# Three buffer sets instead of two in a prefix phase, and a weight load moved behind it

### What is the reference?

```python
def token_mixer(h, w_in, ...):
    z = h @ w_in                                   # h = rms_norm(x, n_pre_mix)
    zu, zv, xr, gr = jnp.split(z, [512, 1024, 1536], axis=-1)
    y_g = gmlp_group(zu, zv, ln_v_g, ln_v_b, w_s, b_s)
    y_r = rglru_group(xr, gr, conv_w, conv_b, w_a, b_a, w_x, b_x, lam)
    y = jnp.concatenate([rms_norm(y_g, g_out_gmlp), rms_norm(y_r, g_out_lru)], axis=-1)
    return y @ w_out

def rglru_group(xr, gr, ...):
    xc = causal_dwconv(xr, conv_w, conv_b)         # 4 taps
    r = sigmoid(xc @ blockdiag(w_a) + b_a)
    i = sigmoid(xc @ blockdiag(w_x) + b_x)
    log_a = -8.0 * r * softplus(-lam)
    a = exp(log_a)
    bterm = sqrt(-expm1(2.0 * log_a)) * (i * xc)
    h = associative_scan(a, bterm)                 # h[t] = a[t] * h[t-1] + bterm[t]
    return gelu(gr) * h

h = x + rms_norm(token_mixer(rms_norm(x, ...)), ...)
h = h + rms_norm(mem_cross_attention(rms_norm(h, ...), rms_norm(mem, ...)), ...)
h = h + rms_norm(swiglu(rms_norm(h, ...)), ...)
```

### What was edited?

A third prefix set, S2, is made between S0 and S1, and the prefix tiles take S0, S2, S1 in turn, with up to three tiles being recorded at a time. To find room, the prefix sets lose their own ta and tm: these are now the two halves of xt, the tile that x is loaded into. The sets now begin at R0, where w_in lies, so S0 covers the region of w_in. The 512 columns of w_in that the prefix needs are loaded into a tile of their own, w_xr, and all four quarters of w_in are loaded after the prefix (in the order 0, 3, 1, 2). The four quarters share one byte range, so each waits for the one before it.

```diff
--- before.py
+++ after.py
@@ -428,15 +428,16 @@
             S.thi4, S.thr4 = alias(xn_off, [4, N], F32), alias(sq_off, [4, N], F32)
             S.B_thi4 = [[S.B_xn[2 * c], S.B_xn[2 * c + 1]] for c in range(4)]
             S.B_thr4 = [[S.B_sq[2 * c], S.B_sq[2 * c + 1]] for c in range(4)]
-            tm_, S.B_tm4, _ = allocb([4, N], F32, 4, "tm")
-            S.tm4 = [tm_[:, c, :] for c in range(4)]
             xcb_, S.B_xcb4, _ = allocb([4, N], BF16, 4, "xcb")
             S.xcb4 = [xcb_[:, c, :] for c in range(4)]
             if kind == "P":
-                ta_, bta_, _ = allocb([4, N], F32, 4, "ta")
-                S.ta4 = [ta_[:, c, :] for c in range(4)]
-                S.B_ta4 = [[b_] for b_ in bta_]
+                S.ta4 = [S.xt[:, c, :] for c in range(4)]
+                S.B_ta4 = [[S.B_xt[c]] for c in range(4)]
+                S.tm4 = [S.xt[:, 4 + c, :] for c in range(4)]
+                S.B_tm4 = [S.B_xt[4 + c] for c in range(4)]
             else:
+                tm_, S.B_tm4, _ = allocb([4, N], F32, 4, "tm")
+                S.tm4 = [tm_[:, c, :] for c in range(4)]
                 S.gu, S.B_gu, _ = allocb([4, N], F32, 4, "gu")
                 S.ggr, S.B_ggr, _ = allocb([4, N], F32, 4, "ggr")
                 S.gv, S.B_gv, gv_off = allocb([S.NC, 512], F32, S.NC, "gv")
@@ -459,8 +460,18 @@
         win_rng = B_win1[0].rng
         B_win = [Buf("w_in%d" % j, rng=win_rng) for j in range(4)]
         W_BASE = ar.off
+        ar.off = R0
         S0 = make_set("p0", NT, "P", xrhP[0][:, :, 0:NT + 4], xrh_bufs(0, 0, NT + 4, "xrhp0"))
+        S2 = make_set("p2", NT, "P")
         S1 = make_set("p1", NT, "P", xrhP[1][:, :, 0:NT + 4], xrh_bufs(1, 0, NT + 4, "xrhp1"))
+        x2_off = ar.off
+        xrh2 = ar.alloc([4, XW], F32, "xrh2")
+        S2.xrh = xrh2[:, :, 0:NT + 4]
+        S2.B_xrh = [Buf("xrhp2%d" % c, rng=(x2_off + c * XW * 4, x2_off + (c * XW + NT + 4) * 4)) for c in range(4)]
+        w_xr, bwx_, _ = allocb([KC, 512], BF16, 1, "w_xr")
+        B_wxr = bwx_[0]
+        PS = [S0, S2, S1]
+        P_END = ar.off
         ar.off = W_BASE
         set_off = []
         MS = []
@@ -470,6 +481,7 @@
             ii, c0, c1 = xv[i]
             MS.append(make_set("m%d" % i, NM, "M", xrhP[ii][:, :, c0:c1], xrh_bufs(ii, c0, c1, "xrhm%d" % i)))
         set_off.append(ar.off)
+        assert ar.off >= P_END, (ar.off, P_END)
         w_out, bwo_, _ = allocb([KC, D], BF16, 1, "w_out")
         B_wout = bwo_[0]
         assert ar.off <= TOTAL
@@ -597,7 +609,8 @@
         kb.op(pool, lambda e: e.memset(state, 0.0), writes=B_state)
         kb.op(pool, lambda e: e.memset(xrhP[0], 0.0), writes=S0.B_xrh)
         kb.op(pool, lambda e: e.memset(xrhP[1], 0.0), writes=S1.B_xrh)
-        wload(w_in[:, :, 1024:1536], w_in_d[:, 1024:1536], [B_win[2]])
+        kb.op(pool, lambda e: e.memset(xrh2, 0.0), writes=S2.B_xrh)
+        wload(w_xr, w_in_d[:, 1024:1536], [B_wxr])
         tC, tD = S0.ta4[2], S0.ta4[3]
         kb.dma(sp, lambda e: e.dma_start(out=tC, in_=wab_d), writes=S0.B_ta4[2])
         kb.dma(sp, lambda e: e.dma_start(out=tD, in_=wxb_d), writes=S0.B_ta4[3])
@@ -618,12 +631,17 @@
         CL = 0.9999999
         LNH = -0.6931471805599453
 
-        def xr_proj(S, Snext):
+        def xr_proj(S, Snext, compact=False):
             N = S.N
             for c in range(4):
                 ps, pb = bank()
-                mm_group(ps[:, 0:N], [(w_in[:, k, 1024 + c * 128:1024 + (c + 1) * 128], S.xn[:, k, :]) for k in range(KC)],
-                         [B_win[2]] + S.B_xn, [pb])
+                if compact:
+                    prs = [(w_xr[:, k, c * 128:(c + 1) * 128], S.xn[:, k, :]) for k in range(KC)]
+                    wb_ = B_wxr
+                else:
+                    prs = [(w_in[:, k, 1024 + c * 128:1024 + (c + 1) * 128], S.xn[:, k, :]) for k in range(KC)]
+                    wb_ = B_win[2]
+                mm_group(ps[:, 0:N], prs, [wb_] + S.B_xn, [pb])
                 A(S.xrh[:, c, 3:3 + N], ps[:, 0:N], AF.Copy, [pb], [S.B_xrh[c]])
                 if Snext is not S:
                     A(Snext.xrh[:, c, 0:3], S.xrh[:, c, N:N + 3], AF.Copy, [S.B_xrh[c]], [Snext.B_xrh[c]])
@@ -724,13 +742,13 @@
                         gens.remove((tt, g))
 
         def p_tile(t):
-            S = S0 if t % 2 == 0 else S1
+            S = PS[t % 3]
             last = (t == N_PRE - 1)
-            Sn = S if last else (S1 if t % 2 == 0 else S0)
+            Sn = S if last else PS[(t + 1) % 3]
             load_x(t * NT, S)
             yield
             yield from premix(S)
-            yield from xr_proj(S, Sn)
+            yield from xr_proj(S, Sn, compact=True)
             yield from lru_conv(S, last)
             yield from lru_gates(S)
             yield from lru_b1(S)
@@ -739,13 +757,12 @@
 
         def p_hook(nxt):
             if nxt == 2:
-                wload(w_in[:, :, 0:512], w_in_d[:, 0:512], [B_win[0]])
-                wload(w_in[:, :, 512:1024], w_in_d[:, 512:1024], [B_win[1]])
-                wload(w_in[:, :, 1536:2048], w_in_d[:, 1536:2048], [B_win[3]])
                 wload(w_out, w_out_d, [B_wout])
                 kb.dma(sp, lambda e: e.dma_start(out=lng, in_=lnrow_d[:, 0:512]), writes=[B_ln])
                 kb.dma(sp, lambda e: e.dma_start(out=lnb, in_=lnrow_d[:, 512:1024]), writes=[B_ln])
-        run_pipelined(p_tile, N_PRE, LAG_P, p_hook)
+        run_pipelined(p_tile, N_PRE, LAG_P, p_hook, k=3)
+        for j_ in (0, 3, 1, 2):
+            wload(w_in[:, :, j_ * 512:(j_ + 1) * 512], w_in_d[:, j_ * 512:(j_ + 1) * 512], [B_win[j_]])
 
         MB = MS[2]
         kb.dma(sp, lambda e: e.dma_start(out=MB.gv[:, 0, :], in_=wsT_d), writes=[MB.B_gv[0]])
```

### Where does the old version spend its time?

One profiled execution on the slowest core, in us unless ns is written; L12 is line 12 of the kernel. 1 busy time (PEld: TensorE's weight loads), 2 busy tenths in 40 slices (PEclk: granted clock), 3 DMA queues, 4 the chain that ended last, 5 costly groups with the idle time before them and its releaser, 6 DMA issues.

```text
span 1695.6 us, 25286 instructions; the slowest of 8 cores (1672.2 to 1695.6 us)
## 1 busy us (share of the span) xinstructions
PE 1125.3 (66%) x8296; PEld 841.7 (50%) x8296; DVE 830.0 (49%) x1859; ACT 933.2 (55%) x2167; POOL 17.9 (1%) x25
## 2 busy tenths in 40 slices
PE   0416154252538579478278969764899999999996
PEld 0202011020226356256056747654788788787785
DVE  0568678696858856875542443441132132232221
ACT  1395876959668867877655646551243343343332
POOL 1000000000000000000000000000000000000000
PEclk9957576675769679688587878887899999999998
DMA  8733032130020040038638221349411010010100
GB/s 173 133 67 99 1 99 60 40 100 0 25 57 2 1 150 1 1 106 132 111 125 132 79 78 51 100 101 171 79 51 42 10 51 26 27 50 1 51 26 26
DMA packets 81091, 111.58 MB, mean 66 GB/s; under 512 B 1601, under 2 KB 56001, under 8 KB 80962
## 3 DMA queue, kind: packets, MB, share of 16 engines
q1 hardware_dynamic: 64594, 77.98, 15.7%
q0 software_dynamic: 16368, 31.98, 12.3%
HBM read 116.78 MB, written 25.17 MB: 84 GB/s over the span
## 4 chain that ended last, share of the span: by engine, by line
PE 51%; ACT 19%; DVE 13%; issue 10%; DMA 6%; ACTq 0%; DVEq 0%; SPq 0%
PE ps L514 51%; ACT mem L523 17%; DVE mem L541 9%; DVE mem L530 3%; DMA mem<-xsT 3%; ACT L523 2%; DMA mem<-w_up 2%; DMA mem<-memT 1%; DVE mem L692 1%; DVE mem L537 1%; ACTq L271 0%; DVEq L271 0%; DVE mem L696 0%; PE ps L823 0%; DVE mem L802 0%
## 5 line engine op out<-in xcount | busy, mean ns | idle before, releaser
L514 PE MATMUL ps<-mem 128*128 128x256 bf16 (+1 forms) x8168 | 1103.8, 300 | 535.7 <-ACT mem L523 338.5
L514 PEld LDWEIGHTS ps<-mem 128*128 128x128 bf16 x8168 | 829.4, 103 | 806.8 <-issue 628.0
L523 ACT ACTIVATE mem<-ps 128x256 f32<-128x256 f32 (+2 forms) x777 | 302.8, 404 | 432.8 <-PE ps L514 352.2
L523 ACT ACTIVATE mem<-mem 128x256 bf16<-128x256 f32 (+6 forms) x967 | 415.4, 502 | 145.6 <-DMA mem<-xsT 60.1
L541 DVE SCALAR_TENSOR_TENSOR mem<-mem 128x256 bf16<-128x256 f32 (+3 forms) x680 | 361.1, 586 | 166.4 <-ACT mem L523 162.0
L530 DVE TENSOR_TENSOR mem<-mem,ps 128x256 bf16<-128x256 f32 (+1 forms) x208 | 85.6, 420 | 376.2 <-PE ps L514 363.0
L530 DVE TENSOR_TENSOR mem<-mem 128x256 f32<-128x256 f32 (+3 forms) x580 | 213.5, 432 | 104.1 <-ACT mem L523 102.2
L523 ACT ACTIVATE mem<-ps,mem 128x256 f32<-128x256 f32 (+1 forms) x352 | 176.0, 548 | 156.3 <-PE ps L514 151.2
L523 ACT ACT_TABLE_LOAD x71 | 91.1, 1283 | 17.7 <-PE ps L514 11.0
L692 DVE TENSOR_TENSOR_SCAN mem<-mem 128x512 f32<-128x512 f32 (+1 forms) x80 | 82.9, 1060 | 0.4
L534 DVE TENSOR_SCALAR mem<-mem 128x512 f32<-128x512 f32 (+2 forms) x84 | 31.9, 381 | 99.9 <-ACT mem L523 96.5
(11 more groups left out here) (19 smaller groups left out, 16.3 us busy)
## 6 DMA issues: line engine op xcount, KB each, us to landing
mem<-xsT SPq DMA_DIRECT2D x12, 2048.0 KB, 18.2
mem<-xsT SPq DMA_DIRECT2D x8, 1024.0 KB, 6.6
h1d<-mem SPq DMA_DIRECT2D x8, 1024.0 KB, 5.9
mem<-h1d SPq DMA_DIRECT2D x8, 1024.0 KB, 6.9
h2d<-mem SPq DMA_DIRECT2D x8, 1024.0 KB, 4.7
mem<-h2d SPq DMA_DIRECT2D x8, 1024.0 KB, 5.3
outT<-mem SPq DMA_DIRECT2D x8, 1024.0 KB, 4.2
mem<-w_gate POOLq DMA_DIRECT2D x2, 2816.0 KB, 26.0
```

The costliest lines, as they stand in the source:

```text
L514: ins = e.matmul(out_ap, lhsT=l, rhs=r, start=(i == 0), stop=(i == n - 1))
L523: kb.op(act, lambda e: e.activation(out=out, in_=in_, func=func, **kw), reads, writes, cost=0.2 + out.free_size() * 0.00085, tag=nm, tset= ...
```

### What were the times without the change?

| | us |
|---|---|
| median of 2 runs | 1747.87 |
| lowest, highest run | 1684.24, 1811.51 |
| the profiled execution | 1697.37 |
| its span on the slowest core, core 7 | 1695.6 |
| busy: PE, ACT, DVE | 1125.3, 933.2, 830.0 |

### What happened to the run time?

Faster: a run takes 1.5% less time than it did.

The changed kernel takes 0.9845 of the time of the kernel before (95% interval 0.9799 to 0.9892): 1.55% less, some 26 us. Without the runs in which one die was slowed by its clock, which count in no ratio and no time given here, it took 1656.93 to 1678.81 us and the kernel before 1684.24 to 1699.02 us; the profile of one experiment, the deferral alone, was taken in such a run and is read on a core of the other die. The profiled execution of the changed kernel took 1664.98 us.

The account below looks back on a forecast made before the run. The prediction took neither ACT nor DVE to bound a prefix pair, as each waits while the other works. Its terms, -50 + 48 + 18 + 5, made about 20 us slower than 1684 to 1697 us: 1712 us, range 1650 to 1770.

Parts of the forecast that it names:

- the 2% that had the largest chance: Whole kernel: time within 2% of before, chance 0.40; faster by over 2% had 0.24, slower by over 2% 0.36.
- the sign: Whole kernel: forecast about 20 us slower than the 1684 to 1697 us of the undisturbed runs.
- the gain: Prefix: three tiles together take 90 to 98 us against 107.4 for a pair and a half, about 50 us saved.
- the three costs: Prefix: waits for x at group boundaries about 48 us, exposed w_in loads 18 us, a third x load at the start 5 us.
- The bound: Prefix pair of about 71.6 us: ACT busy 51 and DVE 55 us, so neither engine bounds it.
- w_in exposed for 18 us: Prefix end: four deferred w_in loads start once tile 9 is scanned, take 43 us, about 25 hidden, 18 us exposed.
- 48 us of waits for x: Three boundaries between prefix groups: x loads wait for the tile's scan, 13 to 18 us each, about 48 us.
- The third term, 5 us at the start: Start of the kernel: a third x load adds about 5 us.
- The way to the other side: Prefix: staggered landings pull three tiles apart, load waits fill with another tile's work, groups take 92 us, ending at 1650 us.

### Why was the prediction right in range and wrong in direction?

The forecast was 1712 us, about 20 us slower, in a range of 1650 to 1770 us. The kernel became some 26 us faster (ratio 0.9845): inside a range that was wide enough for either sign, and inside the 2% that had the largest chance, though the interval (0.9799 to 0.9892) just reaches past 2%; but on the other side of the kernel before. So the range holds, while the sign was missed: the gain was sized rightly and two of the three costs were put far too high.

**The main cause is the third tile in flight.** With only the third set taken back and all else left as changed, the kernel took 1745.19 us, 1.0368 of the time before. The deferral of w_in alone, with two sets, gave 1.0110. So the other two parts of the change are costs, and the third set pays for both: a tile costs 34.0 us instead of 36.0 us in the steady part of the prefix, as ACT and DVE have a third tile's work while the others wait on a stage. With no wait for x in the pairs or groups, it is 35.9 us with two sets (deferral alone) and 32.5 us with three (x loads cut to 128 KB). The Trainium skill, "Perfetto Trace Analysis", section "Optimization Strategy", says that the same gap repeating on the engine that should be saturated can mean that there is no room for the next tile; the trace agrees: DVE, the busier of the two, idled 17.3 to 17.4 us in each of three pairs of 71.8 us before.

**The bound was read rightly.** The forecast said that neither ACT nor DVE bounds a pair, at 51 and 55 busy us of 71.6, and that three tiles together would take 90 to 98 us with no load to wait for, which gave a gain of 50 us. With the x loads cut to 128 KB the groups took 104.6, 94.3 and 93.6 us: the last two in the middle of that, the first one above it. Nine tiles then cost 31.9 us less than nine at 36.04 us, and the last group won 15.3 us up to the first store of a mixer tile: 47.2 us for the 50 that were forecast. By groups it was 3.6, 13.8, 14.5 and 15.3 us, so part of that agreement is luck: the first group won little, and the last one won its share, as the trace reads, by running into the mixer.

**The step that failed first: w_in exposed for 18 us.** The forecast let the four deferred loads start when the prefix was nearly over, as it took the tiles to run nearly in step. With two sets the deferral alone does show such a start: the first load went out 5.1 us before the last scan ended, PE waited 7.8 us for w_in, and the first mixer store came 14.3 us later after that scan than in the kernel before. (How much of this is w_in is open: the chain of waits went through a load of x for the mixer, 16.5 us, instead.) With three sets the first tile of the last group was done 29.6 us before the last scan, the first w_in load went out at 430.3 us and the last at 459.5 us, and PE waited 0.7 us. The mixer's projection by w_in began 15.2 us before the last prefix scan ended, where it used to begin 3.8 us behind it. The stretch from the last scan to the first mixer store even shrank, from 114.8 to 111.3 us. The term was not 18 us but none. The forecast had carried the lag of a pair over to a group of three.

**The second term mis-sized: 48 us of waits for x.** The forecast charged 13 to 18 us at each of three boundaries, and the wait is there: the chain of waits (what ended last, followed back) has x loads of 13.1, 14.4, and 10.2 and 12.3 us at them, 50.0 us in all. But cutting the loads to 128 KB shortened the groups by only 13.1 us in all. A stretch on the chain is not its worth when it is taken away: ACT in fact idled only 20.2 us for x in that part of the prefix, since two more tiles had work for it. With two sets nothing covers the wait, and there the same sharing of xt cost 13 us for each pair (71.8 to 84.7 us on the mean).

**The third term, 5 us at the start,** was small and is 2.5 us (first scan at 117.3 instead of 114.9 us). That is a net of all that changed at the start: with two sets and all else as changed the first scan came at 103.0 us.

**The sum.** On core 6: 2.5 us lost at the start, 18.8 us won in nine tiles (9 x 36.04 less 305.57 us), and 16.1 us won in the last group, whose third tile adds 19.9 us up to the first mixer store (from the group's first scan 148.3 us, against 128.4 us for the last pair) where a tile used to cost 36.0 us, as the mixer's first projections now run beside it. Together 32.4 us, of the 32.5 us seen at that store; 6.9 us of them are lost again behind it. In the forecast's own terms that is -47.2 for the third tile, 13.1 for the x loads, nothing for w_in and 2.5 for the start, -31.6 us, where the forecast had -50 + 48 + 18 + 5.

**The way to the other side that the forecast named** was that the tiles pull apart and fill the load waits, groups of 92 us in all, and 1650 us. That is the direction it took; the second and third group came to 99.2 and 97.6 us, and 4.9 and 4.0 us less when the x loads were cut: the waits for x were covered in part only.

What stays open: the list scheduler finds another order for every engine when the sets change, and the third tile's worth was not parted from that order. Why the 6.9 us are lost behind the first mixer store is not known. Three sets with ta and tm of their own were not tried with whole loads, as they do not fit beside the rest. What idles DVE for the 13 to 15 us that are left in a group without load waits was not taken apart either.

### What carries over to other kernels?

Where the busiest engine still idles (here DVE was busy 76% of a pair) and two tiles run in step, a third tile in flight can be worth more than what making room for it costs; but price each cost in the new schedule, not in the old one: an extra tile also covers the waits that sharing a buffer brings, and sets the first buffer of a group free earlier for what is to be loaded there. Parts of such a change can each be losses alone (here +1.1% for the deferral, +3.7% for deferral and shared buffers without the third set) and a gain together. And the length of a load on the chain of waits is not its price: here 50 us of it were worth 13 us.

### What did the runs show of the hardware that was not expected?

On core 6 the 2 MB loads of x landed in a median of 12.7 us after the change, against 16.2 us before (18.2 us on core 7), though more of them were meant to be under way at once. With two sets that share xt it was 13.8 us, and with the deferral alone 19.4 us. So the gain is not from the early w_in loads having gone. In both kernels with the short times a load is issued when a scan ends, in the two others when x has been read. There the two loads of a pair went out about 3.3 us apart (138.81 and 142.07 us, for one), and with the short times, behind the first loads of the phase, 5.6 us or more apart (278.61 and 284.26 us with two sets that share xt). Whether that is why was not tried.
